# Attention's opening reordered, and GpSimd adds the output halves of groups 0 to 9

**Trace summary.** The page is one execution under the profiler, slowest core; times in us unless marked ns, Lnnn a source line. Parts: engine busy times, 40 slices in busy tenths (PEclk is TensorE's granted clock), DMA queues, the critical chain, the costliest instruction groups (busy, mean ns, idle before and its releaser), DMA issues. The chain is left out here.

```text
span 2640.7 us, 40128 instructions
## 1 busy us (share of the span) xinstructions
PE 2591.1 (98%) x13799; PEld 2410.3 (91%) x13799; DVE 2054.9 (78%) x3857; ACT 1496.6 (57%) x2550; POOL 1537.0 (58%) x1114
## 2 busy tenths in 40 slices
PE   8999999999999999999999988999999999999998
PEld 8999999999999999999999967878889999877886
DVE  6377799999999999998363568999977666657656
ACT  6377578686868787785222367777760101326553
POOL 1100187787878796889345558543347663976562
PEclk9999999999999999999999989999999999999999
DMA  5433333233433332323465564222138976642221
GB/s 181 129 118 128 120 102 118 99 114 109 132 107 122 99 122 88 114 88 123 132 209 167 178 171 115 80 66 70 54 129 316 351 264 212 230 158 100 95 85 57
DMA packets 279959, 359.94 MB, mean 136 GB/s; under 512 B 37905, under 2 KB 227985, under 8 KB 279117
## 3 DMA queue, kind: packets, MB, share of 16 engines
q1 hardware_dynamic: 171667, 219.73, 26.0%
q10 hardware_dynamic: 108090, 137.66, 15.0%
HBM read 216.94 MB, written 139.74 MB: 135 GB/s over the span
## 5 line engine op out<-in xcount | busy, mean ns | idle before, releaser
L1762 PE MATMUL psum<-hT_hi,j_whi 128*128 128x416 f32 x2432 | 864.9, 356 | 1.6 <-ACT j_out L1601 0.8
L1762 PE MATMUL psum<-hT_hi,j_wlo 128*128 128x416 f32 x2432 | 852.7, 351 | 0.0
L1762 PE MATMUL psum<-hT_lo,j_whi 128*128 128x416 f32 x2432 | 851.6, 350 | 0.0
L1314 POOL TENSOR_TENSOR v_y<-v_y,v_product 128x422 f32<-128x422 f32 x459 | 562.9, 1264 | 88.9 <-ACT v_product L1296 88.9
L449 DVE TENSOR_SCALAR_CACHE_REDUCE s_tie<-s_key,s_bits 128x640 bf16<-128x640 f32 (+14 forms) x352 | 464.3, 1319 | 12.3
L1762 PEld LDWEIGHTS psum<-hT_hi,j_whi 128*128 128x128 f32 x2432 | 456.2, 188 | 11.2 <-issue 2.6
L1762 PEld LDWEIGHTS psum<-hT_lo,j_whi 128*128 128x128 f32 x2432 | 457.4, 188 | 9.0 <-issue 1.6
L1762 PEld LDWEIGHTS psum<-hT_hi,j_wlo 128*128 128x128 f32 x2432 | 456.2, 188 | 5.5
L1296 ACT ACTIVATE v_product<-v_x,v_taps 128x422 f32<-128x422 f32 x510 | 303.1, 641 | 81.4 <-POOL v_y L1314 58.7
L1601 ACT ACTIVATE j_out<-psum 128x416 f32<-128x416 f32 x285 | 144.9, 509 | 323.4 <-PE psum L1762 312.2
L1521 POOL TENSOR_TENSOR j_wlo<-j_w,j_whi 128x1024 fp32r<-128x1024 f32 x59 | 143.8, 2437 | 313.8 <-ACT j_whi L1581 313.8
(11 more groups left out here) (372 smaller groups left out, 4947.0 us busy)
## 6 DMA issues: line engine op xcount, KB each, us to landing
T_dram<-j_out ACTq DMA_DIRECT2D x58, 624.0 KB, 2.9
j_w<-in_w_in ACTq DMA_DIRECT2D x59, 512.0 KB, 3.8
T_dram<-j_out ACTq DMA_DIRECT2D x60, 416.0 KB, 2.4
m_gate<-T_dram SPq DMA_DIRECT2D x60, 416.0 KB, 5.6
m_oraw<-B_dram SPq DMA_DIRECT2D x15, 832.0 KB, 8.6
M_dram<-m_merged ACTq DMA_DIRECT2D x10, 832.0 KB, 7.1
n_x<-in_x_prompt SPq DMA_DIRECT2D x16, 512.0 KB, 6.1
G_dram<-f_prepsums ACTq DMA_DIRECT2D x8, 1024.0 KB, 5.6
```

The source lines that it names most:

```text
L1314: pool.tensor_tensor(y[k % 2][:], y[k % 2][:], product[n % RING][:], ALU.add).then_inc(added, 1)
L1762: last = pe.matmul(bank, w[p][:, k, :], h[:, k, t0:t0 + SPAN], start=(k == 0 and q == 0), stop=(k == KD - 1 and q == 2))
```

**Timings so far.**

| what | us |
|---|---|
| time, median of 3 (lowest to highest) | 2644.74 (2643.83 to 2645.25) |
| profiled execution's own time | 2642.72 |
| its span | 2640.7 |
| TensorE busy (matmuls) | 2591.1, 98% |
| TensorE weight loads busy | 2410.3, 91% |
| VectorE busy | 2054.9, 78% |
| ScalarE busy | 1496.6, 57% |
| GpSimd busy | 1537.0, 58% |
| attention, from its first score to its last groups | about 1531 to 1960 of the span |

**Reference program.**

```python
h = rms_norm(x, norm_g)
aq, ak, av, iq, ik, iw, za, uv, zb, glu, zc, gates = split_columns(h @ w_in)
# attention: each query keeps the top-k visible keys by indexer score
logits = einsum('btgrd,btkgd->btgrk', qg, kg) * HEAD_DIM ** -0.5
logits = logits - slopes * dist                  # ALiBi
prob = softmax(where(valid, logits, -inf))
o_a = einsum('btgrk,btkgd->btgrd', prob, vg)
merged = ga * ((o_a * silu(za)) @ w_a) + gb * ((o_b * silu(zb)) @ w_b) + gc * ((o_c * silu(zc)) @ w_c)
x = x + merged @ w_out                           # then a gated PLE sum and a final RMSNorm
```

**Modification.** The projection's output buffer takes its five spans in another order, so that VectorE's first writes into that space need to wait only for the stores of the first spans. ScalarE runs one exponential on a spare column before its first use. The keys beyond the first 512 are split in two pieces (512 to 1024 after the first groups, 1024 to 2048 in groups 12 and 13, both on ScalarE and VectorE). GpSimd, which summed the output's halves from group 10 on, sums those of groups 0 to 9 as well; VectorE did it there, reading one half from PSUM. GpSimd's sum is two additions, `o = low half + 0` and `o = high half + o`, both from `o_raw`, and ScalarE copies both halves for it.

```diff
+    place = lambda r: (r + 3) % len(SPANS)
...
+    c.wait_for_first_outputs = lambda eng: (eng.wait_ge(stored[0], 32), eng.wait_ge(stored[1], 16 * SLOTS))
...
-                act.activation(out[:, r, :], c.psum[:, bank_of(j, b), 0:SPAN], FUNC[JOBS[j][2]]).then_inc(bank_read, 1)
+                act.activation(out[:, place(r), :], c.psum[:, bank_of(j, b), 0:SPAN], FUNC[JOBS[j][2]]).then_inc(bank_read, 1)
...
-                act.dma_start(c.T_dram[slot, :, first * SPAN:end * SPAN], out[:, first:end, :].rearrange("q b t -> q (b t)")
+                act.dma_start(c.T_dram[slot, :, first * SPAN:end * SPAN], out[:, place(first):place(end - 1) + 1, :].rearrange("q b t -> q (b t)")
...
-    splits += [(k_hi[g][:, FIRST_KEYS:], k_lo[g][:, FIRST_KEYS:], krest[g][:], (c.rest_full[g], 32)) for g in range(KVH)]
+    NEAR = SEQ // 2
+    piece = lambda g, a, b: (k_hi[g][:, a:b], k_lo[g][:, a:b], krest[g][:, a - FIRST_KEYS:b - FIRST_KEYS], (c.rest_full[g], 32))
+    splits += [piece(g, FIRST_KEYS, NEAR) for g in range(KVH)]
...
+    splits += [piece(g, NEAR, SEQ) for g in range(KVH)]
...
-    SPLITS_AT = {2: (2,), 3: (3,), 5: (4,), 6: (5,)}
+    SPLITS_AT = {2: (2,), 3: (3,), 5: (4,), 6: (5,), 12: (6,), 13: (7,)}
+    FAR_KEYS = next(group for group in groups if group.keys > NEAR)
...
-    SUMMED_BY_GPSIMD = range(LATE_GROUPS.stop, last_prompt.n - 1)
+    SUMMED_BY_GPSIMD = range(last_prompt.n - 1)
...
+                if group.i == FAR_KEYS.i:
+                    pe.wait_ge(operands, FAR_SPLIT + group.g)
...
+        act.activation(c.scale[:, 0:1], c.zero[:], ACT.Exp)
...
-                c.wait_for_outputs(vec)
+                c.wait_for_first_outputs(vec)
...
-            if unit is groups[KVH].units[0]:
-                c.wait_for_last_output(vec)
```

More of the change, by code:

```diff
@@ L1597, in evacuate @@
                 c.wait_for_scale(act)
-                act.activation(out[:, r, :], c.psum[:, bank_of(j, b), 0:SPAN], ACT.Identity, scale=c.scale[:, slot - S_Q:slot - S_Q + 1]
+                act.activation(out[:, place(r), :], c.psum[:, bank_of(j, b), 0:SPAN], ACT.Identity, scale=c.scale[:, slot - S_Q:slot - S_Q + 1]
                                ).then_inc(bank_read, 1)
             else:
-                act.activation(out[:, r, :], c.psum[:, bank_of(j, b), 0:SPAN], FUNC[JOBS[j][2]]).then_inc(bank_read, 1)
+                act.activation(out[:, place(r), :], c.psum[:, bank_of(j, b), 0:SPAN], FUNC[JOBS[j][2]]).then_inc(bank_read, 1)
             if j < 2:
                 act.wait_ge(bank_read, q + 1)
-                act.dma_start(c.T_dram[slot, :, t0:t0 + SPAN], out[:, r, :]).then_inc(stored[r], 16)
+                act.dma_start(c.T_dram[slot, :, t0:t0 + SPAN], out[:, place(r), :]).then_inc(stored[r], 16)
             elif b in ((1, 3, 4) if j == SLOTS - 1 else (1, 4)):
@@ L2339, in stage_attend @@
         splits.append((dst[:, :, 0:HD], dst[:, :, HD:P], vraw[1][:, :, g * HD:(g + 1) * HD], (values_full, 16)))
+    splits += [piece(g, NEAR, SEQ) for g in range(KVH)]
     SECOND_ROWS_AT = ((last_prompt, 12), (groups[-1], 2))
-    SPLITS_AT = {2: (2,), 3: (3,), 5: (4,), 6: (5,)}
+    SPLITS_AT = {2: (2,), 3: (3,), 5: (4,), 6: (5,), 12: (6,), 13: (7,)}
+    FAR_KEYS = next(group for group in groups if group.keys > NEAR)
+    assert FAR_KEYS.g == 0 and FAR_KEYS.n - KVH > 13
     WIDE = next(group for group in groups if len(group.tiles) > HALF)
     assert WIDE.n > 7
-    FIRST_KEYS_SPLIT, KEYS_SPLIT, VALUES_SPLIT = 1, 3, 5
+    FIRST_KEYS_SPLIT, KEYS_SPLIT, VALUES_SPLIT, FAR_SPLIT = 1, 3, 5, 7
     late_splits = [(ks_hi[g][:, PAST:], ks_lo[g][:, PAST:], new_k[g][:], P) for g in range(KVH)]
```

**Estimate beforehand.** GpSimd's extra sums were the costly part, with TensorE bound from group 12 on: 18.6 us added less 10.9 idle is 7.7, less 1.7 at the opening is 6; 2644.7 + 6 = 2650.7 us, between 2644.5 and 2655.5.

**Outcome.** About level: a run takes 0.49% more time than it did.

The kernel with the change took 2657.03 us (median of four runs, 2656.44 to 2658.09) against 2644.28 us before: 12.75 us slower, a ratio of 1.0049 with a 95% interval of 1.0037 to 1.0061. The direction is the one forecast, the size is twice the forecast 6 us, and the time lies 1.5 us above the top of the range.

What follows compares the result with a forecast made beforehand.

Steps and rivals of the forecast that it cites:

- That GpSimd would be the limit: Attention, groups 0 to 9: GpSimd's two more additions per group, 2.3 us, are the costly part; ScalarE, then TensorE, stand still.
- The work added: GpSimd in groups 2 to 9: eight sums of 2.3 us bring 18.6 us.
- The idle time to take it up: GpSimd from 1580 to 1640 us: idle 1.0 + 4.6 + 5.3 = 10.9 us, leaving 7.7 us of excess.
- The opening's gain of 1.7 us: Attention's opening: store wait dropped and table loaded early, so the first exponential comes about 1.7 us sooner, not more.
- The move of the far keys' split: Two thirds of the later keys' split, from groups 2 and 3 to 12 and 13, VectorE as loaded there: about even.
- The path: ScalarE's copy waits until GpSimd has read the previous one from the single buffer; the first such group shows 0.26 us.
- That nothing would be caught up: From group 12 on TensorE has little idle time and bounds what follows attention, so the 6 us delay should stay.
- The way to the other side: ScalarE and three transposition banks absorb late copies, GpSimd fills gaps, opening's 1.7 us remains: about 2642 us; no separate chance given.

**Why the direction was right and the size was half of it.**

The main cause, shown by doing it alone: GpSimd adds the output halves of ten more groups, two additions for each, and these sums fill its program in a stretch of attention where it had little time to spare. With nothing but those sums moved to GpSimd the kernel took 2655.49 us against 2644.64 us, 10.85 of the 12.75 us; with all of the change but those sums it took 2646.73 us, 2.1 above. With one of the two additions left out in each of these sums, the change took 2651.54 us against 2644.95, so the loss falls with the amount of work.

The forecast was 18.6 us of added work on GpSimd, less 10.9 us of its idle time, less 1.7 us gained at attention's opening: 6 us. The step that failed is the count of idle time: of the 10.9 us only 7.8 could be used. The gain of 1.7 us was 0.1. These two make 4.7 of the 6.75 us that the forecast lacked; the other 2 us fit the moved split of the far keys (positions 1024 to 2048), which was put at nothing and which the runs price at 2 to 3.

- **That GpSimd would be the limit** was forecast, and held. From its query split at 1567 us to the end of group 10's sum it has 0.36 us of idle time in 73.6 us; before it had 8.2 in 62.7. The sum's two additions took 1.04 and 1.28 us on GpSimd, where VectorE's one addition, with one half read from PSUM, took 0.67 us. The Trainium skill, page "GPSIMD Engine Reference", in its introduction, calls GpSimd the wrong choice for ordinary elementwise arithmetic, with VectorE about twice as fast; 1.28 against 0.67 us agrees with that, and the other addition brings the price here to 2.3 us.
- **The work added**, forecast as eight sums of 2.3 us = 18.6 us, was right: without its idle time GpSimd's program in that stretch grew from 54.54 to 73.28 us, by 18.7.
- **The idle time to take it up was mis-sized.** The prediction took all that GpSimd was not busy between 1580 and 1640 us, 10.9 us. But a full GpSimd shows 18.8 to 19.0 us of work in 20, as the stages after show: some 3 of the 10.9 us are the gaps of under 0.1 us between its instructions, which the full program has as well. And 1.18 us of it lies behind the sum of group 10, where the extra work was already due, while 1.32 us ahead of 1580 were left out. Waits counted one by one from the query split to the end of that sum are 8.2 us; 0.36 stayed, so 7.8 us were taken up.
- **The opening's gain of 1.7 us did not come.** The first exponential came 1.0 us sooner, not 1.7, since VectorE was held by the swish stage's store until 1533.99 us. And the gain ended at the next wait: GpSimd's query split started at 1567.03 us against 1567.17, when the queries had landed, whose load SyncE issues behind ten others. The forecast with both terms put right is 18.7 - 7.8 - 0.1 = 10.8 us, and that is how late ScalarE's copy of group 11's output was (1640.76 against 1629.99 us). The opening alone, without extra sums and without moving the far keys, took 2644.17 us against 2644.95, no difference that can be measured.
- **The move of the far keys' split was called even and was not.** The delay of ScalarE's copies of the outputs grew from 10.8 to 14.35 us between groups 11 and 13, where the two 128x1024 splits now lie; they took VectorE 1.72 and 2.65 us in a stage where it was busy 19.64 of 20 us. With the sums alone the delay grew by 0.2 us there. Taking the work out of groups 2 and 3 gave nothing that lasted: in the run without the extra sums the copies came sooner up to group 3, and at group 4 TensorE then stood still for 3.63 us, waiting for GpSimd's split of the queries. By the times the move costs 2 to 3 us, which is likely rather than shown: without it the kernel took 2644.17 us, with it 2646.73, each without the extra sums.
- **The path was named too narrowly.** The prediction let the backlog reach TensorE through the single buffer of ScalarE's copy. The waits do stand there: 18.1 us in all between 1555 and 1660 us, of them 10.21 at group 3. But with a second buffer those waits vanished and the kernel still took 2657.32 us: in the profiled execution (2665.31 us) TensorE waited 11.6 us for the query splits that GpSimd makes, and VectorE 17.9 us for distances whose loads stand behind GpSimd's finished outputs. And with the sum put ahead of the split, which takes the wait at group 3 away, the kernel took 2655.73 us. GpSimd, whose program was full, passed its backlog on through whatever it made next.
- **That nothing would be caught up** held: from group 14 to group 30 the copies are 14.33 to 14.39 us late, without drift, and TensorE is busy for 97.4 of 100 us there in both kernels.
- **The way to the other side**, that late copies would be absorbed by the three transposition banks, did not happen: ScalarE's wait of 10.21 us at group 3 became a wait of 10.06 us on VectorE and of 4.36 us on TensorE.

What stays open: the exact price of the far keys' move, since single runs of the kernel without the extra sums spread from 2645.4 to 2650.2 us, and 1.8 us of its profiled execution's delay were there before attention began.

**What to carry to other kernels.**

When work is moved to an engine that looks half idle, add up its program in order, from its last forced wait to the point where the work is due, and count only the waits in between: in this case the difference of a stage's length and its busy time also held the gaps between instructions. A wait that is taken away at the front is worth no more than the next wait that does not move, here a load of queries. Where the receiver was full, as here, a second buffer or another order moved the wait to another consumer and left the time as it was.

**What the runs showed of the hardware that was not expected.**

VectorE's split of keys, a subtraction with both operands in SBUF, took very different times for one shape. In the run without the extra sums a 128x512 piece met an idle GpSimd (VectorE's timeline):

```profile
1559.35 0.68 DVE L2523 TENSOR_TENSOR a_klo<-a_krest,a_khi 128x512 fp32r<-128x512 f32 x1
```

In the changed kernel a piece of this shape ran beside GpSimd's additions and took twice as long:

```profile
1547.40 1.26 POOL L2275 TENSOR_TENSOR a_oa<-a_oraw,a_oa 64x512 f32<-64x512 f32 x1
1547.84 1.38 DVE L2523 TENSOR_TENSOR a_klo<-a_krest,a_khi 128x512 fp32r<-128x512 f32 x1
1548.63 1.73 POOL L2260 TENSOR_TENSOR a_factor<-a_factor,a_za 64x512 f32<-64x512 f32 x1
```

The second far piece met GpSimd's query split in the same way:

```profile
1651.71 1.89 POOL L2251 TENSOR_TENSOR a_qs<-a_q,zero 128x1024 fp32r<-128x1024 f32 x1
1652.03 2.65 DVE L2523 TENSOR_TENSOR a_klo<-a_krest,a_khi 128x1024 fp32r<-128x1024 f32 x1
1653.68 3.23 POOL L2253 TENSOR_TENSOR a_qs<-a_q,a_qs 64x1024 fp32r<-64x1024 f32 x1
```

Such a piece took 1.22 us in the run with the sum ahead of the split, where GpSimd was idle when it began, and that subtraction of GpSimd took 2.4 us elsewhere. The Trainium skill, page "SBUF — State Buffer", section "Who interferes with whom", says that a VectorE instruction with two inputs in SBUF contends with a GpSimd instruction that reads SBUF. The rows agree: 0.68 against 1.38 us and 1.22 against 2.65 us on VectorE, and 2.4 against 3.23 us on GpSimd. They also look like turns rather than a shared slowing: the far piece ended 1.08 us after GpSimd's instruction before it (1653.60 to 1654.68), a little less than it takes alone, and GpSimd's subtraction 2.23 us after the far piece (to 1656.91); in the first set the same two distances are 0.56 and 1.14 us. So work that was moved to GpSimd, or set beside it, was dearer here than its rows elsewhere say.
